# Threshold search by bits: five of its 31 steps at another place in the vector engine's program

## The edit

Five steps leave the periods (the second ones of periods 1 to 4 and that of period 6) and enter projection tiles 8 to 12, which then run two steps each behind their convolution. Periods -2 to 5 then hold one step each, period 6 none. The number of steps and all sizes stay.

```diff
-        EARLY = 18
-        IN_PERIOD = {-2: (18,), -1: (19,), 0: (20,), 1: (21, 22), 2: (23, 24), 3: (25, 26), 4: (27, 28), 5: (29,), 6: (30,)}
+        EARLY = 23
+        IN_PERIOD = {n: (25 + n,) for n in range(-2, 6)}
...
         def bits_of(i):
-            steps = [0] * 5 + [1, 1, 1] + [1] * 15 + [0]
+            steps = [0] * 5 + [1, 1, 1] + [2] * 5 + [1] * 10 + [0]
...
                             ins.then_inc(S("b_conv" if s < 3 else "pb_moved"), 1)
-                        select_step(dve, bits_of(i)[0])
+                        for k in bits_of(i):
+                            select_step(dve, k)
```

## The program it belongs to

```python
logits = jnp.einsum('bqhd,bsd->bqhs', q_idx_b, k_idx).astype(F32)
score = jnp.einsum('bqh,bqhs->bqs', w_b.astype(F32), jax.nn.relu(logits))
score = jnp.where(admissible[None], score, -jnp.inf)
_, idx = lax.top_k(score, topk)                     # topk = 256
...
qkv = jax.nn.silu(causal_conv(qkv, conv_w))         # mixer B, width 4
state = (state * jnp.exp(g_last)[..., None]         # its recurrence over chunks of 64
         + jnp.einsum('bhcd,bhce->bhde', k_c * jnp.exp(g_last - g_c)[..., None], v_new))
```

## Where the time went without the edit

| what | value |
|---|---|
| median of three runs | 2570.74 us (2570.46 to 2573.26) |
| profiled execution | 2570.85 us; its span 2569.1 us |
| PE busy | 2483.1 us, 97% |
| DVE busy | 1538.8 us, 60% |
| POOL busy | 215.8 us, 8% |
| chain that ended last | PE 88%, DVE 6%, ACT 3%, issue 2% |
| DVE L2072, the counts of the steps | 186 (31 steps of six), 165.9 us, mean 941 ns |

### One profiled run, no edit

The page is one execution under the profiler, slowest core; times in us unless marked ns, Lnnn a source line. Parts: engine busy times, 40 slices in busy tenths (PEclk is TensorE's granted clock), DMA queues, the critical chain, the costliest instruction groups (busy, mean ns, idle before and its releaser), DMA issues.

```text
span 2569.1 us, 34009 instructions
## 1 busy us (share of the span) xinstructions
PE 2483.1 (97%) x13110; PEld 1953.7 (76%) x13110; DVE 1538.8 (60%) x2635; ACT 1008.4 (39%) x1818; POOL 215.8 (8%) x243
## 2 busy tenths in 40 slices
PE   9999989989889999999999998999999999999998
PEld 6587778865557788888888786776878888888786
DVE  5489967846545776666543637628676566653454
ACT  5323234545434443333322424438343333333333
POOL 4025534310000000000010000000000000000000
PEclk9999979989999999999999999999999999999999
DMA  6121100000004413323274441110332323336342
GB/s 194 38 74 42 49 9 11 2 34 1 1 25 133 138 58 90 91 66 99 79 238 143 135 132 33 49 48 19 91 115 83 99 66 92 89 101 235 123 157 106
DMA packets 207184, 217.54 MB, mean 85 GB/s; under 512 B 12496, under 2 KB 174304, under 8 KB 203568
## 3 DMA queue, kind: packets, MB, share of 16 engines
q1 hardware_dynamic: 204080, 196.13, 24.6%
q0 software_dynamic: 2944, 19.24, 2.1%
HBM read 172.35 MB, written 42.47 MB: 84 GB/s over the span
## 4 chain that ended last, share of the span: by engine, by line
PE 88%; DVE 6%; ACT 3%; issue 2%; POOL 0%; DVEq 0%; ACTq 0%; POOLq 0%
PE ps L335 24%; PE ps L337 24%; PE ps L336 24%; PE ps L2947 3%; PE ps L2924 1%; PE ps L2935 1%; ACT d_p L1582 1%; DVE met L2072 1%; PE ps L2311 1%; PE ps L2325 1%; PE ps L2320 1%; PE ps L2364 1%; PE ps L1854 1%; PE ps L2288 1%; PE ps L2373 1%
## 5 line engine op out<-in xcount | busy, mean ns | idle before, releaser
L324 DVE TENSOR_TENSOR wlo<-wraw,whi 128x1024 fp32r<-128x1024 f32 x152 | 186.3, 1227 | 369.7 <-ACT whi L318 369.4
L318 ACT ACTIVATE whi<-wraw 128x1024 fp32r<-128x1024 f32 x166 | 175.0, 1055 | 354.6 <-PE ps L337 336.9
L335 PE MATMUL ps<-ahi,whi 128*128 128x512 f32 x704 | 275.3, 391 | 6.6 <-DVE hT L962 4.3
L337 PE MATMUL ps<-ahi,wlo 128*128 128x512 f32 x704 | 273.9, 389 | 0.0
L336 PE MATMUL ps<-alo,whi 128*128 128x512 f32 x704 | 273.9, 389 | 0.0
L335 PE MATMUL ps<-uhi,whi 128*128 128x512 f32 x608 | 245.5, 404 | 10.2 <-DVE acc L1480 3.7
L335 PE MATMUL ps<-q_T,whi 128*128 128x512 f32 x640 | 249.2, 389 | 1.6 <-ACT upr L763 1.6
L337 PE MATMUL ps<-q_T,wlo 128*128 128x512 f32 x640 | 249.0, 389 | 0.0
L336 PE MATMUL ps<-q_T,whi 128*128 128x512 f32 x640 | 249.0, 389 | 0.0
L335 PE MATMUL ps<-q_B,whi 128*128 128x512 f32 x608 | 238.9, 393 | 2.4 <-DVE q_B L494 2.4
L337 PE MATMUL ps<-uhi,wlo 128*128 128x512 f32 x608 | 237.7, 391 | 0.0
(11 more groups left out here) (465 smaller groups left out, 4501.5 us busy)
## 6 DMA issues: line engine op xcount, KB each, us to landing
wraw<-in_ffn_w_down_dram SPq DMA_DIRECT2D x88, 512.0 KB, 3.7
wraw<-in_ffn_w_gate_dram SPq DMA_DIRECT2D x44, 512.0 KB, 5.2
araw<-acts SPq DMA_DIRECT2D x88, 256.0 KB, 3.9
wraw<-in_ab_w_in_dram SPq DMA_DIRECT2D x24, 512.0 KB, 3.8
park<-hT POOLq DMA_DIRECT2D x3, 4096.0 KB, 12.3
wraw<-in_ffn_w_up_dram SPq DMA_DIRECT2D x24, 512.0 KB, 5.2
acts<-sgA SPq DMA_DIRECT2D x12, 1024.0 KB, 4.6
raw<-in_ffn_w_up_dram SPq DMA_DIRECT2D x20, 512.0 KB, 4.0
```

Source lines behind the costliest of these rows:

```text
L318: nc.scalar.activation(as_raw(whi[:, t.slot, :]), raw, ACT.Copy).then_inc(S("w_high"), 1)
L324: eng.tensor_tensor(as_raw(wlo[:, t.slot, :]), raw, as_raw(whi[:, t.slot, :]).bitcast(F32), ALU.subtract).then_inc(S("w_split"), 1)
L335: nc.tensor.matmul(dst, wh, xh, start=start, stop=False, **kw)
L337: return nc.tensor.matmul(dst, wl, xh, start=False, stop=stop, **kw)
```

## Forecast, written ahead of the run

The prediction took VectorE as full where the steps arrive, though TensorE is busy for 97% of the span. The projection's +35 us less 12.5 us from the periods gave about +22 us: 2592 us, range 2578 to 2603 us.

## Timing with the edit

Slower: a run takes 1.0% more time than it did.

The changed kernel took 2598.34 us (median of four runs, 2597.15 to 2599.27), the kernel before 2572.0 us (median of four, 2570.46 to 2576.09): a ratio of 1.010 with a 95% interval of 1.0082 to 1.0117, or about 26 us more. The profiled execution took 2599.27 us.

A forecast was written before the change was run, and what follows sets the result against it.

The forecast's parts named there:

- VectorE is full where the steps arrive, and a second step has no gap to hide in: Projection tiles 8 to 13: VectorE shows no idle time at 12.3 us per tile; TensorE at most two tiles ahead.
- The price of a step: Second step in projection tiles 8 to 12: 6 to 8.4 us each, likely 7.5; five at 30 to 42, likely 37.
- The expected extra: Second step in the projection tiles: meeting GpSimd's work lengthens it beyond the undisturbed 5.9 us; a short operation took 2.32 us.
- The strongest way that it saw to "not slower": Tiles: GpSimd ends before the first short operation, five steps cost 17 us less 2; periods gain 14 us; about 2572 us.
- About 2 us are given back by tile 19: Projection, tiles 13 to 19: VectorE can win back about 2 us of the delay before tile 19's convolution.
- The periods give back 2.9 us each, 11.6 us in all, and 1 us in period 6: Periods losing a step: 2.9 us for each of four, 23.35 against 20.46 us, and perhaps 1 us in period 6.
- the projection was put at +35 us: Projection: with five added steps, less about 2 us won back, it ends some 35 us later.

## Review

### Why the prediction was right in direction, and in size partly by luck

**The main cause.** Five more steps in projection tiles 8 to 12 delay the projection by 28.9 us, because VectorE had no idle time there: the tiles went from 12.31 to 18.24 us each, back to back. With the five steps left out of the program altogether, and nothing put into the tiles, the kernel took 2572.59 us, 0.9998 of the time before (0.9981 to 1.0014); with them in the tiles 1.010. So nearly the whole of the measured 26 us is the price of the steps in the tiles, and the periods returned next to nothing.

**"VectorE is full where the steps arrive, and a second step has no gap to hide in"** was right. One step added to tile 8 alone set back the convolution of tile 19 by 6.6 us against the same step in tile 7, where VectorE had waited 9.88 us and the step cost nothing up to tile 19. The prediction left out that TensorE was full as well: in the kernel before it waited for nothing between 160 and 320 us. With two engines at their limit side by side, 0.8 us was won back.

**The price of a step, put at 6 to 8.4 us and likely 7.5, measured 5.93 us**, just under its range. This term was mis-sized, by 5 x 1.6 = 8 us. The expected extra was a collision with GpSimd in the second step. GpSimd has three operations per tile behind a convolution, and the third ended as the first step did; the second step then ran undisturbed, at the 5.9 us that the prediction itself gives for such a step. GpSimd's timeline of the changed kernel, tile 8:

```profile
170.62 2.40 POOL L1792 TENSOR_TENSOR bT<-bT,tmpA 128x1024 f32<-128x1024 f32 x1
172.96 2.40 POOL L324 TENSOR_TENSOR wlo<-wraw,whi 128x1024 fp32r<-128x1024 f32 x1
```

The last ends at 175.36 us; VectorE's short operation that began at 173.08 us ends at 175.39 us, and the next takes 0.17 us. The prediction had taken the higher price from a step in tile 20, but there GpSimd had two operations of this kind left, 4.75 us from 310.01 us. The strongest way that it saw to "not slower" asked that GpSimd be done before the first step's short operations, so that both steps run undisturbed. Only the second one did, the first still met GpSimd (2.31 us). That way also reckoned with 14 us from the periods, where the prediction's own sum has 12.5 us.

**"About 2 us are given back by tile 19"** measured 0.8 us (29.65 us put in, 28.87 us late).

**"The periods give back 2.9 us each, 11.6 us in all, and 1 us in period 6"** is the step that failed. It measured 2.4 us in the periods with two steps and -2.0 us in period 6. The 20.46 us for a period with one step was read between two VectorE rows, of which the first was held back by the counts of the period before (3.01 us behind TensorE's first product with the state) and the second was not (0.12 us). The mark to read was that product on TensorE: its period is 22.75 us with one step, and with none (the run without any step in the periods shows the same 22.75 us); with two it was 23.35 us, the added 0.6 us falling at the beginning of the period that follows. TensorE waited four times, 0.5 us each, for a VectorE operation between 433 and 525 us in the three kernels with second steps in the periods, and not once in the three without. A second step thus cost 0.6 us, not 2.9, since VectorE's counts lay in time in which it waited for TensorE's products.

**Period 6** took 22.90 us in the kernel before, which has a step there. In five profiles without one it took 22.90 us (no step in any period), 24.90 us (the changed kernel), 21.47 us (one step more in tile 7), 25.91 us (one step more in tile 8) and 26.85 us (the five steps left out). TensorE's products are the same 309 and the time in which it does not work 1.62 or 1.63 us in all six, so the step cost no waiting; what differs is the mean granted clock: 0.78, 0.78, 0.73, 0.84, 0.67 and 0.64. In the kernel before the clock fell between 530 and 536 us (mean 0.88), while TensorE worked for 4.92 of the 6 us, and from 536 to 542 us it was 0.50, the level of 1.2 GHz. What makes the low stretch longer in one run than in another was not tried apart, so the -2.0 us are not shown to be a price of the change; without them the steps in the tiles and the periods make 28.84 - 2.39 = 26.45 us.

The Trainium skill, page "TensorE: Matmul & The Clock Gate", Part 1, says that the array has these two levels, that recent activity decides between them, and that the same kernel can differ from run to run. The traces agree on the levels, with 1.00 and 0.50, and on the differences, with means of 0.64 to 0.84 for the same work in six kernels. With activity the fall behind the 9.15 us wait in the tiles agrees (0.50 from 204 to 209 us); what lets the clock fall in period 6, where TensorE hardly waits, no run here shows.

**The sum.** The two mis-sized terms lay in opposite directions: the projection was put at +35 us and came at +28.9 us, the periods at -12.5 us and came at -0.4 us. The forecast of 22 us was near the measured 26 us (28.4 us between the two profiled executions) by luck, because the errors of 6 and 12 us partly cancelled.

### What to carry to other kernels

Before work is moved from one stage to another, look in the trace for idle time of its engine in both: here the work left gaps, where it had cost 0.6 us a piece, for a full stretch, where it cost 5.9 us; the same piece was free in the gap of 9.88 us ahead of the first convolution. A pipeline's period is read at the engine that sets the pace; an interval between two rows of an engine with its own backlog can be short only because it began late.

### What was not expected of the hardware

VectorE's two short operations behind the counts, 128x6 elements, took 0.17 us each in tile 7 of the kernel before, and 0.71 and 2.31 us in tile 8 while GpSimd worked; they ended at 172.98 and 175.32 us, GpSimd's operations at 172.96 and 175.31 us. The counts beside GpSimd kept their times (the longest took 1.28 us in tile 7 and 1.27 us in tile 8). The Trainium skill, page "SBUF — State Buffer", section "Who interferes with whom", says that a VectorE instruction with two SBUF inputs contends with a GpSimd instruction that reads SBUF, and that one with at most one SBUF input outside the two-port modes doesn't. The trace agrees: the short ones read two tiles of SBUF, a convolution reads PSUM and SBUF and takes 3.9 us for its three parts throughout.

The kernel's time varies with TensorE's clock. One stretch of some 25 us, period 6 of the delta rule, took 21.47 to 26.85 us for the same products in six profiles, at mean clocks of 0.84 to 0.64. Of the ten runs with the five steps left out, the three under 2570 us had a mean granted clock of 0.987 over the whole kernel and the three over 2581 us one of 0.980. In which stretches the others of the ten lost it is not shown, as only one of them was profiled.
